# Differential attention's norm: the sum of squares taken by ScalarE per block instead of VectorE per head

**Profiler page.** One profiled execution on the slowest core, in us unless ns is written; L12 is line 12 of the kernel. 1 busy time (PEld: TensorE's weight loads), 2 busy tenths in 40 slices (PEclk: granted clock), 3 DMA queues, 4 the chain that ended last, 5 costly groups with the idle time before them and its releaser, 6 DMA issues.

```text
span 2546.3 us, 31476 instructions
## 1 busy us (share of the span) xinstructions
PE 2412.2 (95%) x12119; PEld 1952.0 (77%) x12119; DVE 1497.9 (59%) x2559; ACT 933.3 (37%) x1706; POOL 687.8 (27%) x389
## 2 busy tenths in 40 slices
PE   7989988889999999999999989888989999999998
PEld 6667877778888777778887867666868888888887
DVE  2698988762766777763229137775466545544225
ACT  3556636661223222231113225654443233332112
POOL 2012210001134444442223210112123454442220
PEclk9999998999999999999999999998989999999999
DMA  5014542213314455544232210001232223233233
GB/s 164 17 47 138 205 142 95 96 57 131 123 57 134 143 168 156 163 162 175 91 108 83 91 34 26 25 18 67 88 103 66 92 68 99 83 127 122 99 108 116
DMA packets 216861, 260.01 MB, mean 102 GB/s; under 512 B 16364, under 2 KB 145916, under 8 KB 216712
## 3 DMA queue, kind: packets, MB, share of 16 engines
q1 hardware_dynamic: 216712, 258.00, 30.9%
HBM read 198.14 MB, written 59.82 MB: 101 GB/s over the span
## 4 chain that ended last, share of the span: by engine, by line
PE 75%; DVE 15%; ACT 3%; DMA 2%; issue 2%; POOL 1%; SPq 1%; POOLq 0%; DVEq 0%; ACTq 0%
PE bank L545 10%; PE bank L547 9%; PE bank L546 9%; PE bank L1876 7%; PE bank L1878 7%; PE bank L1877 7%; PE bank L521 5%; PE bank L523 5%; PE bank L522 5%; DVE rest L2496 3%; PE bank L1384 2%; DVE junk L1097 2%; DVE res L1319 2%; DVE took L2501 1%; PE bank L564 1%
## 5 line engine op out<-in xcount | busy, mean ns | idle before, releaser
L502 POOL TENSOR_TENSOR wl<-raw,wh 128x1024 fp32r<-128x1024 f32 x117 | 295.7, 2543 | 1351.0 <-ACT wh L485 1351.0
L545 PE MATMUL bank<-wh,yh 128*128 128x512 f32 x768 | 301.4, 393 | 4.2 <-POOL wl L502 1.7
L546 PE MATMUL bank<-wl,yh 128*128 128x512 f32 x768 | 299.3, 390 | 0.0
L547 PE MATMUL bank<-wh,yl 128*128 128x512 f32 x768 | 299.2, 390 | 0.0
L497 POOL TENSOR_TENSOR wl<-res,wh 128x512 fp32r<-128x512 f32 x144 | 198.4, 1400 | 149.3 <-ACT wh L482 132.2
L485 ACT ACTIVATE wh<-raw 128x1024 fp32r<-128x1024 f32 x117 | 123.1, 1056 | 309.9 <-PE bank L547 292.5
L1876 PE MATMUL bank<-yh,wh 128*128 128x512 f32 x576 | 225.2, 391 | 0.0
L1878 PE MATMUL bank<-yh,wl 128*128 128x512 f32 x576 | 224.2, 389 | 0.0
L1877 PE MATMUL bank<-yl,wh 128*128 128x512 f32 x576 | 224.1, 389 | 0.0
L497 POOL TENSOR_TENSOR wl<-raw,wh 128x512 fp32r<-128x512 f32 x108 | 156.5, 1463 | 230.4 <-ACT wh L482 230.4
L2075 DVE TENSOR_TENSOR res<-bank,res 128x512 f32<-128x512 f32 x96 | 65.6, 690 | 192.7 <-PE bank L547 192.7
(11 more groups left out here) (342 smaller groups left out, 5407.7 us busy)
## 6 DMA issues: line engine op xcount, KB each, us to landing
early<-in_w_cond SPq DMA_DIRECT2D x96, 256.0 KB, 2.9
raw<-in_w_gu SPq DMA_DIRECT2D x44, 512.0 KB, 4.1
raw<-in_w_down SPq DMA_DIRECT2D x44, 512.0 KB, 3.6
raw<-in_w_in SPq DMA_DIRECT2D x40, 512.0 KB, 4.2
qk_d<-res SPq DMA_DIRECT2D x36, 512.0 KB, 4.2
raw<-in_w_gate SPq DMA_DIRECT2D x22, 512.0 KB, 4.2
raw<-in_w_up SPq DMA_DIRECT2D x22, 512.0 KB, 4.4
res<-in_x SPq DMA_DIRECT2D x16, 512.0 KB, 8.2
```

What stands on the lines that cost most here:

```text
L502: pool.i.tensor_tensor(wl[n % NU][:, :], raw_of(u)[:, :], wh[n % NU][:, :].bitcast(F32), ALU.subtract).then_inc(*po.up(("wl", u)))
L545: pe.i.matmul(bank[:, 0:wide], xa, h[:, c:c + wide], start=k == 0, stop=False)
L546: pe.i.matmul(bank[:, 0:wide], xa, l[:, c:c + wide], start=False, stop=False)
L547: last = pe.i.matmul(bank[:, 0:wide], xb_, h[:, c:c + wide], start=False, stop=k == nk - 1)
```

**Starting point.**

| | before |
|---|---|
| time, median of 3 runs | 2549.51 us (2547.9 to 2552.49) |
| profiled execution: time, span | 2548.04 us, 2546.3 us |
| busy in the span: TensorE, VectorE, ScalarE, GpSimd | 95%, 59%, 37%, 27% |
| chain that ended last: TensorE, VectorE, ScalarE | 75%, 15%, 3% |
| a table load of ScalarE | 1.28 us |
| table loads at the square root of the norm, and at Exp | 4 and 4 |

**Computes.**

```python
def rms_norm(x, g):
    xf = x.astype(jnp.float32)
    ms = jnp.mean(xf * xf, axis=-1, keepdims=True)
    return (xf * lax.rsqrt(ms + LN_EPS) * g.astype(jnp.float32)).astype(x.dtype)

def diff_attention(q, k, v, lam, lam_init, subln_g):
    ...
    def block(args):
        ...
        p = jax.nn.softmax(logits, axis=-1)
        attn = p[:, :, 0] - lam * p[:, :, 1]
        return jnp.einsum('bhts,bshe->bthe', attn.astype(v.dtype), v)

    o = from_blocks(lax.map(block, (to_blocks(q, Q_BLOCK), jnp.arange(nblk))))
    o = rms_norm(o, subln_g) * (1.0 - lam_init)
    return o.reshape(bn, s, B_WIDTH)
```

**Change tried.** ScalarE's eviction of a block is followed by a second ScalarE instruction over the same PSUM bank, a Square with the same scale whose accumulator sums along the row; it writes that sum to the block's column of the norm's statistics. The squares themselves go to a scratch tile. The second instruction waits for the first, and the bank is given back by the second. VectorE's multiplication and reduction over the head, and their waits, are gone.

```diff
@@ act_outputs
-            act.i.activation(osb[g % 2][:, 128 * i:128 * i + 128], uses.held[tile][:, 0:128], ACT.Copy,
-                             scale=small((t, "rc"), 2)[:, 0:1]).then_inc(*av.frees(uses, tile))
+            bank, rc = uses.held[tile], small((t, "rc"), 2)[:, 0:1]
+            act.i.activation(osb[g % 2][:, 128 * i:128 * i + 128], bank[:, 0:128], ACT.Copy, scale=rc).then_inc(*av.up())
+            act.wait_ge(*av.now())
+            act.i.activation(junk_a[:, 0:128], bank[:, 0:128], ACT.Square, scale=rc,
+                             accum_out=small(("subln", g), 24)[:, i:i + 1]).then_inc(*av.frees(uses, tile))
@@ dve_subln
-            ss, ob = small(("subln", h), 24), osb[h % 2]
+            ss = small(("subln", h), 24)
             dve.wait_ge(*av.after((place_of["b", h, 7], "out")))
-            dve.wait_ge(*dv.now())
-            dve.i.tensor_tensor(tcum[:, :], ob[:, :], ob[:, :], ALU.mult).then_inc(*dv.up())
-            dve.wait_ge(*dv.now())
-            dve.i.tensor_reduce(ss[:, 0:8], tcum.rearrange("p (n c) -> p n c", n=8), AX.X, ALU.add).then_inc(*dv.up())
-            dve.wait_ge(*dv.now())
             dve.i.tensor_scalar(ss[:, 0:8], ss[:, 0:8], 1.0 / 128, LN_EPS, ALU.mult, ALU.add).then_inc(*dv.up(("subln_var", h)))
```

**Effect.** Change in run time: -0.21%.

The changed kernel takes 2544.85 us, median of 22 runs, against 2549.62 us before: a ratio of 0.9979 (95% interval 0.9973 to 0.9986), so 3.6 to 6.9 us faster. Single runs scatter (2537.26 to 2552.81 us after, 2545.94 to 2553.96 before); the profiled execution took 2547.4 us, with a span of 2545.6 us, and is one of the longer ones.

The account below looks back on a forecast made before the run. No engine alone was taken to set the attention stage's pace, but a chain of waits changing between TensorE, VectorE and ScalarE. About 5 us gained less 5 us for the Squares made about nil: 2550.0 us, between 2543.5 and 2556.0.

Parts of the forecast that it names:

- The gain was put at about 5 us: Attention-stage norms: removing VectorE's multiplication and reduction shortens waits by about 2 us at the third head, 1.5 at two others.
- The Squares were put at 5 us: Attention stage: of 32 blocks, 10 were counted at which the half microsecond added on ScalarE reaches the chain of waits.
- The two ways of the delay, the bank and the copies: After each eviction: the bank is given back 0.5 us later, and ScalarE's next copy of turned weights comes later too.
- The fourth head gives nothing: Norm of the fourth head: no gain, since VectorE waits 1.43 us for TensorE before it can scale the head.
- No table load came with the Squares: ScalarE, between Exp and Square: table loads given under 3 in 100, as the kernel's other Squares carry none.
- The feared limit on ScalarE from 500 to 545 us: Some 14 blocks add 7 us to ScalarE's 35.6 of 45, making it the limit: 2557 us; slower had chance 0.23.

**Why the prediction was wrong.**

The main cause of the outcome: VectorE's multiplication and reduction over a head held up TensorE at the norms, and with them TensorE did more of its work at the lower of its two clocks than without. Their removal alone, with nothing put in their place, made the kernel 15.5 us faster (ratio 0.9939, 0.9926 to 0.9952). The Squares take some 10 us of it back, and the kernel ends 4.8 us faster by the medians, 0.9979 by the ratio. A second run without Squares, in which VectorE kept its operations for the fourth head alone, gave 0.9956 (0.9944 to 0.9969); by that one the removal is worth 11 us and the Squares take 6 back. The predicted 2550.0 us is only some 5 us off because gain and cost were both put too low, and that is luck.

- **The gain was put at about 5 us, all of it shorter waits: this term failed.** It was made of 2 us at the third head, where TensorE stood for 2.35 us, and 1.5 us at the first and the second; a change of TensorE's clock was put at nothing. From the start of the first Exp to that of the last, TensorE does the same 1144 matrix multiplications in each of these kernels. Before, this took 184.95 us, 158.2 busy and 26.8 idle, at a mean granted clock of 0.87. Without VectorE's operations and without Squares it took 176.22 us, 151.5 busy and 24.8 idle, at 0.90. So of 8.7 us gained 2.0 are shorter waits and 6.7 are less busy time for the same work; the run that kept the operations for the fourth head, the same program up to there, gave 2.0 and 7.2. Head by head the Exps run ahead of those before by 4.3 us behind the first norm, by 6.2 us behind the second and by 8.7 us at the last Exp. Behind the first, which the prediction put at 1.5 us, TensorE's mean granted clock from 417.5 to 450 us was 0.84 before and 1.00 without the operations. What a wait costs was read from its length, and the stretch at the lower of the two clocks (1.2 GHz) that followed it was not counted. That the clock follows these waits is read from the profiles; no run held it up at the norms. The profile gives 4.1 us more behind the last Exp; how much of that is luck of one execution stays open, since ten filler multiplications for TensorE, put into the tail of the kernel before, took the same 4.1 us out of one profile and nothing out of the median of 12 runs.
- **The Squares were put at 5 us, ten blocks at half a microsecond: near the idle time that they add, and too little for what they cost once VectorE's operations were gone.** Put on top of the kernel before, with VectorE's operations kept, they raised TensorE's idle time up to the last Exp from 26.8 to 32.1 us; put on top of the kernel without those operations, which makes the changed kernel, from 24.8 to 28.9 us. These 5.3 and 4.1 us are near the 5, though not by ten half microseconds: TensorE waited for a Square nine times in either, up to 2.4 and 3.0 us. The busy time of the same multiplications went opposite ways, down by 3.5 us in the first pair (granted clock 0.87 to 0.90) and up by 3.3 us in the second. So the time up to the last Exp grew by 1.8 and by 7.4 us, and over the whole kernel the Squares cost nothing on the kernel before (ratio 0.9995, 0.9986 to 1.0003) and 6 to 10 us on the kernel without VectorE's operations. The sum had no term for the clock here either, and why it went up in one pair and not in the other stays open.
- **The two ways of the delay, the bank and the copies, were named rightly.** Neither pays alone. Giving the bank back at the eviction, with the Square still ahead of the copies, cut the transposes' wait from 10.1 to 5.6 us and left the ratio at 0.9977. Moving the Square behind the copies, with the bank still held, raised the wait to 17.3 us and the ratio to 1.0004. Both together gave 2537.34 us, ratio 0.9967 (0.9955 to 0.9979), with the same instructions on ScalarE, and TensorE's idle time up to the last Exp was 25.4 us, against 24.8 us without Squares. So it is likely the Square's place in ScalarE's order, and not ScalarE's busy time, that costs most. Against the early bank alone the intervals overlap (0.9967 to 0.9986), so the copies' share is likely and not proved.
- **The fourth head gives nothing: held in the trace.** After the change VectorE waits 5.38 us for TensorE there, where it waited 1.43 us, and it scales the head no earlier. With VectorE's operations kept for this head alone and no Squares the median was 2534.8 us, against 2534.32 us with none of them; the ratios (0.9956 and 0.9939, with overlapping intervals) do not separate the two.
- **No table load came with the Squares: held.** Root and Exp keep four loads each, with 32 Squares between the Exps. The Trainium skill (ScalarE activation tables: per-element evaluation and per-set limits, What a function is on this engine) says that two functions in one set need no switch; the trace agrees, and its loads take the 1283 ns that the page states. The Trainium skill (ScalarE: Activation LUTs, What ACT_TABLE_LOAD costs) puts a switch at about 2.66 us with a drain; here the root started 1.29 us after its load began (518.13 to 519.42 us), and the measurement decides.
- **The feared limit on ScalarE from 500 to 545 us did not come as a loss.** The prediction's slower end was ScalarE as the limit there, and 2557 us. ScalarE rose from 35.6 to 39.4 of 45 us, and the kernel took 2544.85 us; with the Squares out of the way of bank and copies nearly the same ScalarE work (37.6 us) went with 2537.34 us.

Up to the last Exp the profiles split the gain of the removal into wait and busy time; for the rest of the 15.5 us, 4.1 us of the tail and some 3 us elsewhere or between executions, that split is not settled.

**What to carry to other kernels.**

Before a wait is given a price, take the same stretch of work in two profiles and split TensorE's time into busy and idle: here 8.7 us gained were 2.0 us of waiting and 6.7 us of busy time for the same 1144 multiplications. Price a removal and an addition together: the same 32 Squares cost nothing on the kernel before and 6 to 10 us once VectorE's operations were gone. Work moved onto an in-order engine goes behind whatever others wait for, and works from a copy that does not hold a shared buffer; look at both before giving it a price per instruction. A wait of TensorE costs its own length and, where the rows show the granted clock falling behind it, the slower stretch as well.

**What the runs showed of the hardware.**

The same 1144 matrix multiplications of TensorE kept it busy for 158.2 us at a mean granted clock of 0.87 and for 151.5 us at 0.90. Two executions of the same instructions, before and with the filler that comes later, agreed up to the last Exp within 0.02 us (184.95 and 184.97 us, both at 0.87), so those slower stretches came back at the same places. In the tail behind, the granted clock was 0.60 from 565 to 582 us in one and 1.00 in the other, and the tail took 40.8 or 36.7 us, while the medians did not differ (ratio 1.0001). Runs of the changed kernel lie up to 15.6 us apart (2537.26 to 2552.81 us); no run shows what makes that scatter. Where an effect is a few microseconds, the place of a gain in one profile has to be checked against the medians.

A ScalarE Square over 128x128 took 0.37 us out of PSUM with its scale read from a tile, and 0.31 us out of SBUF without one; its accumulator read is an instruction of its own, 0.19 us.
